# Modulation rows by twos, respread sums, and norms applied tile by tile in a two-block fp32 transformer kernel

### Which function is being tuned?

```python
def second_block(x, c, ...):
    mod = jnp.einsum('bd,lde->lbe', jax.nn.silu(c), ada_w) + ada_b[:, None]
    for i in range(DEPTH_2):                       # 2 layers
        sh_t, sc_t, g_t, sh_c, sc_c, g_c = [m[:, None] for m in jnp.split(mod[i], 6, axis=-1)]
        h = x * (1.0 + sc_t) + sh_t
        if i % N_MIXERS == 0:
            y = _dsa_mixer(h, ...)                 # index scores, top-k keys, attention over them
        else:
            y = _diff_mixer(h, ...)                # difference of two softmaxes
        x = _layer_norm(DN_ALPHA * x + (1.0 + g_t) * y, ln_g[i, 0], ln_b[i, 0])
        h = x * (1.0 + sc_c) + sh_c
        y = _sqrelu_mlp(h, mlp_w1[i], mlp_w2[i])   # 1024 -> 4096 -> 1024
        x = _layer_norm(DN_ALPHA * x + (1.0 + g_c) * y, ln_g[i, 1], ln_b[i, 1])
    return x
```

### Which lines change?

The 16 rows behind the final norm are loaded two at a time into two new buffers of two rows each; before, two buffers of one row. The counts of rows per unit in two projections of the first block are other ones. `dve_post` centres, scales and makes the low part tile by tile. The residual's rescaling (`dve_kept`) leaves `dve_post` and goes into the first pair of the differential attention and into units 1 to 8 of each MLP. TensorE takes three units abreast at the norms ahead of the MLPs and of the differential attention. `pe_turning` multiplies `ones` by the identity into a bank that nothing reads, ahead of the first units behind norms. `hi_ahead` at the start of the differential attention stands behind the copies of keys and queries.

```diff
+MOD_TWOS = (MLP_MODS - OUT_MODS) // 2
...
+        mod_two = [at(125.5 + 50 + 8 * x, f"mod_two{x}", [P, 2, D]) for x in range(2)]
...
+        def pe_abreast(pe, r, banks, pairs, ready):
+
+            pe.wait_ge(lo_done, RING * r + len(banks))
             for k in range(8):
                 ready(k)
-                for j in range(2):
-                    ins = product(j, (k,), bank(b + j), pairs[k:k + 1], start=(k == 0), stop=(k == 7))
+                for j, b in enumerate(banks):
+                    ins = product(j, (k,), bank(b), pairs[k:k + 1], start=(k == 0), stop=(k == 7))
                     if k == 7:
                         ins.then_inc(unit_done, 1)
...
+        def pe_turning(b, n):
+
+            for _ in range(n):
+                nc.tensor.matmul(bank(b, P), ones[:], ident[:], start=True, stop=True)
...
             pe_spread(pe, tl, 6, 6, 7)
+            pe_turning(3, 13)
 
         def out_mods(u):
 
-            return 0 if u == 0 else 2 if u >= 7 else 1
+            return 0 if u in (0, 15) else 2 if u in (2, 4, 6) or u >= 8 else 1
...
-            for x in range(2):
-                modulation(OUT_MODS + x, x)
-            n = OUT_MODS + 2
+
+            def modulation_two(q):
+
+                n = OUT_MODS + 2 * q
+                if q >= 2:
+                    sp.wait_ge(modx_used, n - 2)
+                sp.dma_start(mod_two[q % 2][:], w_modr[n:n + 2].rearrange("c p d -> p c d")).then_inc(
+                    mod_landed[q % 2], 16)
+
+            for q in range(2):
+                modulation_two(q)
             for u in range(RING + 3, 4 * RING):
                 weights(R_DSA_IN + u // RING, u % RING)
-                for x in range(2):
-                    if n < MLP_MODS:
-                        modulation(n, n % 2)
-                        n += 1
+                if u - RING - 1 < MOD_TWOS:
+                    modulation_two(u - RING - 1)
...
-            hi_ahead(act, *unit_at(1, 0, 0))
             key_out(0)
             query_out(0)
+            hi_ahead(act, *unit_at(1, 0, 0))
+            value_out(0)
+            exponentials(0)
             hi_ahead(act, *unit_at(1, 0, 1))
-            exponentials(0)
+            flipped(0)
             hi_ahead(act, *unit_at(1, 0, 2))
-            value_out(0)
-            flipped(0)
...
+            inverse = bank(7 if which == 0 else 6)
             for k in range(KC):
-                v.tensor_tensor(xk(k), xk(k), bank(6 if which == 0 else 1), ALU.subtract)
-            dve.drain()
...
+                v.tensor_tensor(xk(k), xk(k), bank(6 if which == 0 else 1), ALU.subtract).then_inc(centred, 1)
+                if k == 0:
+                    if (layer, which) == (0, 1):
+                        dve_modulated(dve, layer, which)
+                    dve.wait_ge(sums_done, tl["mean"] + 1)
+                if k >= 2 and not last:
+                    dve_low(dve, tl, rhk, rlk, k - 2, T)
+                dve.wait_ge(centred, tl["cen"] + k + 1)
+                dve_scale(dve, tl, xk, k, T, inverse)
...
+            if not last:
+                for k in range(KC - 2, KC):
+                    dve_low(dve, tl, rhk, rlk, k, T)
+
+        def dve_kept(dve, c, b, k):
+
+            nc.vector.scalar_tensor_tensor(xk(k), xk(k), col("ln_g", c + k), bank(b), ALU.mult, ALU.mult)
             dve.drain()
...
+            nc.vector.tensor_scalar(xk(k), xk(k), col("ln_b", c + k), ALPHA, ALU.add, ALU.mult)
...
+            def kept(p, n):
+                for k in (2 * n, 2 * n + 1):
+                    if p == 0:
+                        dve_kept(dve, 8, 6, k)
...
                 normalised(u)
+                kept(p, 0)
...
                                     ALU.subtract).then_inc(L["hl"], 1)
+                    if i == 0 and 1 <= n <= KC:
+                        dve_kept(dve, 16 * a, 7, n - 1)
...
+                dve.wait_ge(mod_landed[n % 2], 16 * (OUT_MODS // 2 + n // 2 + 1))
                 for x in range(2):
                     m = tl["mod"]
-                    if m == OUT_MODS:
-                        dve.wait_ge(crow_in, 64)
-                    dve_mod(dve, m % 2, m // 2 + 1, MODX[:, m:m + 1], crow2)
+                    row = mod_two[n % 2][:, x, :]
+                    v.scalar_tensor_tensor(row, row, 1.0, crow2[:], ALU.mult, ALU.mult,
+                                           accum_out=MODX[:, m:m + 1]).then_inc(modx_used, 1)
...
-            pe_fresh(pe, tl, R_DIFF, 2, main)
-            vals(0, 0)
+            pe_fresh(pe, tl, R_DIFF, (2, 3, 7), main)
             scores(0)
-            vals(0, 4)
...
                     if i == 0 and n == 0:
-                        pe_fresh(pe, tl, r0, 0, main)
-                    elif i or n > 1:
+                        pe_fresh(pe, tl, r0, (0, 1, 2), main)
+                    elif i or n > 2:
...
+            pe_turning(6, 14)
...
+                        pe_turning(7, 28)
...
+            pe_turning(6, 28)
...
+            pe_turning(5, 13)
             pe_diff(pe, tl)
```

More of the change, by code:

```diff
@@ L435, in pe_unit, with pe_pair, pe_fresh @@
             return product(j, range(8), bank(b), pairs, start, stop)
-        def pe_pair(pe, r, b, pairs, ready):
-            pe.wait_ge(lo_done, RING * r + 2)
+        def pe_abreast(pe, r, banks, pairs, ready):
+            pe.wait_ge(lo_done, RING * r + len(banks))
             for k in range(8):
                 ready(k)
-                for j in range(2):
-                    ins = product(j, (k,), bank(b + j), pairs[k:k + 1], start=(k == 0), stop=(k == 7))
+                for j, b in enumerate(banks):
+                    ins = product(j, (k,), bank(b), pairs[k:k + 1], start=(k == 0), stop=(k == 7))
                     if k == 7:
                         ins.then_inc(unit_done, 1)
-        def pe_fresh(pe, tl, r, b, pairs):
+        def pe_pair(pe, r, b, pairs, ready):
+            pe_abreast(pe, r, (b, b + 1), pairs, ready)
+        def pe_fresh(pe, tl, r, banks, pairs):
             def ready(k):
@@ L451, in ready @@
                 pe.wait_ge(norm_lo, tl["lo"])
-            pe_pair(pe, r, b, pairs, ready)
+            pe_abreast(pe, r, banks, pairs, ready)
         def act_squares(act, tl, src, n, w, ready=None):
@@ L578, in dve_centre @@
                 nc.vector.tensor_tensor(src(k), src(k), rinv[:], ALU.subtract).then_inc(centred, 1)
+            tl["cen"] += KC
             dve.drain()
@@ L653, in pe_spread @@
             unfold4(inverse, rinv[:, 3 * P:4 * P]).then_inc(sums_done, 1)
-            tl["cen"] += final + 3
+            tl["cen"] += final + 3 + KC
             tl["made"] += KC
@@ L1637, in dve_post @@
             tl["mean"] += 3
+            tl["cen"] += final + 3
+            inverse = bank(7 if which == 0 else 6)
             for k in range(KC):
-                v.tensor_tensor(xk(k), xk(k), bank(6 if which == 0 else 1), ALU.subtract)
-            dve.drain()
[L1641 to L1653, removed]
-                dve.drain()
-                for k in range(KC):
-                    v.tensor_scalar(X[:, k, :], X[:, k, :], col("ln_b", c + k), ALPHA, ALU.add, ALU.mult)
+                v.tensor_tensor(xk(k), xk(k), bank(6 if which == 0 else 1), ALU.subtract).then_inc(centred, 1)
[7 more added lines that the diff above has]
+                dve_scale(dve, tl, xk, k, T, inverse)
+            tl["cen"] += KC
+            tl["mean"] += 1
+            if not last:
[3 more added lines that the diff above has]
+            nc.vector.scalar_tensor_tensor(xk(k), xk(k), col("ln_g", c + k), bank(b), ALU.mult, ALU.mult)
+            dve.drain()
+            nc.vector.tensor_scalar(xk(k), xk(k), col("ln_b", c + k), ALPHA, ALU.add, ALU.mult)
         def bias_block(dve, a, p, m, b):
@@ L1751, in dve_diff @@
                 normalised(u + 1)
+                kept(p, 1)
                 if more:
@@ L1755, in dve_diff @@
                 normalised(u + 2)
+                kept(p, 2)
                 if p:
@@ L1758, in dve_diff @@
                 normalised(u + 3)
+                kept(p, 3)
                 if more:
@@ L1780, in row_mod @@
                 if n < MODX_N:
-                    dve_mod(dve, n % 2, n // 2 + 1, MODX[:, n:n + 1], crow3)
+                    dve_mod(dve, n % 2, (n - MOD_TWOS) // 2 + 1, MODX[:, n:n + 1], crow3)
                 tl["mod"] += 1
@@ L2170, in _ @@
                 lo_ahead(dve, R_DSA_IN + n // 4, n % 4)
+                if n == 0:
+                    dve.wait_ge(crow_in, 64)
+                dve.wait_ge(mod_landed[n % 2], 16 * (OUT_MODS // 2 + n // 2 + 1))
                 for x in range(2):
                     m = tl["mod"]
-                    if m == OUT_MODS:
-                        dve.wait_ge(crow_in, 64)
-                    dve_mod(dve, m % 2, m // 2 + 1, MODX[:, m:m + 1], crow2)
+                    row = mod_two[n % 2][:, x, :]
+                    v.scalar_tensor_tensor(row, row, 1.0, crow2[:], ALU.mult, ALU.mult,
+                                           accum_out=MODX[:, m:m + 1]).then_inc(modx_used, 1)
```

(11 more changed lines are left out.)

### What did one profiled run look like?

One profiled execution on the slowest core, in us unless ns is written; L12 is line 12 of the kernel. 1 busy time (PEld: TensorE's weight loads), 2 busy tenths in 40 slices (PEclk: granted clock), 3 DMA queues, 4 the chain that ended last, 5 costly groups with the idle time before them and its releaser, 6 DMA issues.

```text
span 3371.3 us, 44837 instructions
## 1 busy us (share of the span) xinstructions
PE 3150.0 (93%) x15685; PEld 2578.4 (76%) x15685; DVE 2470.2 (73%) x4554; ACT 1436.3 (43%) x2461; POOL 253.1 (8%) x237
## 2 busy tenths in 40 slices
PE   7998899989889999999999996898999899889998
PEld 4785556779889999999988874656888666578886
DVE  5998995779989968888888876866656666564344
ACT  5336664343334444444444453463323256543232
POOL 0000000000001023333322100000000000000000
PEclk9999999999999999999999998999999999999999
DMA  6242224633346789999999939312566422123232
GB/s 240 94 149 68 84 76 137 214 105 125 123 162 200 218 309 363 363 359 362 364 383 373 363 110 195 121 39 90 185 188 199 151 74 78 55 71 100 94 100 75
DMA packets 150568, 603.33 MB, mean 179 GB/s; under 512 B 16076, under 2 KB 25420, under 8 KB 133102
## 3 DMA queue, kind: packets, MB, share of 16 engines
q1 hardware_dynamic: 98208, 363.13, 31.3%
q0 software_dynamic: 34528, 207.11, 17.1%
q10 hardware_dynamic: 17646, 30.64, 3.5%
HBM read 549.95 MB, written 50.86 MB: 178 GB/s over the span
## 4 chain that ended last, share of the span: by engine, by line
PE 67%; DVE 20%; ACT 3%; DVEq 3%; issue 3%; DMA 3%; PEld 0%; ACTq 0%; PEldq 0%; SPq 0%; POOL 0%; POOLq 0%
PE ps L424 15%; PE ps L425 14%; PE ps L426 14%; PE ps L2712 5%; PE ps L2713 5%; PE ps L2711 5%; DVE w_lo L407 3%; DMA mod_in<-w_modr 2%; DVE mod_in L1450 2%; DVE nmax L1956 1%; DVE f_sb L1891 1%; DVE A L2082 1%; PE ps L2748 1%; ACT w_hi L402 1%; DVE Pm L1964 1%
## 5 line engine op out<-in xcount | busy, mean ns | idle before, releaser
L424 PE MATMUL ps<-RH,w_hi 128*128 128x512 f32 (+1 forms) x2464 | 928.7, 377 | 60.8 <-DVE RL L529 39.4
L407 DVE TENSOR_TENSOR w_lo<-raw,w_hi 128x1024 fp32r<-128x1024 f32 x535 | 655.1, 1225 | 358.9 <-ACT w_hi L402 345.6
L425 PE MATMUL ps<-RL,w_hi 128*128 128x512 f32 (+1 forms) x2464 | 913.1, 371 | 0.0
L426 PE MATMUL ps<-RH,w_lo 128*128 128x512 f32 (+1 forms) x2464 | 912.8, 370 | 0.0
L402 ACT ACTIVATE w_hi<-raw 128x1024 fp32r<-128x1024 f32 x535 | 564.7, 1056 | 599.5 <-PE ps L426 386.6
L424 PEld LDWEIGHTS ps<-RH,w_hi 128*128 128x128 f32 x2464 | 469.0, 190 | 143.0 <-issue 68.4
L425 PEld LDWEIGHTS ps<-RL,w_hi 128*128 128x128 f32 x2464 | 469.4, 190 | 59.5 <-issue 2.2
L426 PEld LDWEIGHTS ps<-RH,w_lo 128*128 128x128 f32 x2464 | 468.4, 190 | 58.7
L2713 PE MATMUL ps<-w_hi,WL 128*128 128x512 f32 x768 | 300.0, 391 | 0.0
L2712 PE MATMUL ps<-w_lo,WH 128*128 128x512 f32 x768 | 299.8, 390 | 0.0
L2711 PE MATMUL ps<-w_hi,WH 128*128 128x512 f32 x768 | 299.0, 389 | 0.0
(11 more groups left out here) (389 smaller groups left out, 4195.1 us busy)
## 6 DMA issues: line engine op xcount, KB each, us to landing
raw<-w_all SPq DMA_DIRECT2D x536, 512.0 KB, 3.8
mod_in<-w_modr SPq DMA_DIRECT2D x128, 512.0 KB, 4.3
peer_gate_scratch<-Gs POOLq DMA_DIRECT2D x12, 2048.0 KB, 12.1
GL<-peer_gate_scratch POOLq DMA_DIRECT2D x32, 768.0 KB, 7.3
act_scratch<-act_out ACTq DMA_DIRECT2D x72, 192.0 KB, 2.3
act_in<-act_scratch POOLq DMA_DIRECT2D x18, 768.0 KB, 9.2
mod_up<-w_mods SPq DMA_DIRECT2D x4, 2048.0 KB, 18.7
Tb<-bias_row_scratch POOLq DMA_DIRECT2D x32, 256.0 KB, 3.1
```

The costliest lines, as they stand in the source:

```text
L407: nc.vector.tensor_tensor(w_lo[j][:], raw[j][:], w_hi[j][:].bitcast(F32), ALU.subtract).then_inc(lo_done, 1)
L424: nc.tensor.matmul(out_ap, w_hi[slot][:, k, :], rh, start=start and x == 0, stop=False)
L425: nc.tensor.matmul(out_ap, w_hi[slot][:, k, :], rl, start=False, stop=False)
L426: last = nc.tensor.matmul(out_ap, w_lo[slot][:, k, :], rh, start=False, stop=stop and x == n - 1)
```

### What were the times without the change?

| what | number |
|---|---|
| time, median of 3 (range) | 3374.35 us (3369.84 to 3380.05) |
| profiled execution, its time | 3372.93 us |
| profiled span | 3371.3 us |
| TensorE busy | 3150.0 us (93%) |
| VectorE busy | 2470.2 us (73%) |
| ScalarE busy | 1436.3 us (43%) |
| mean granted TensorE clock, full is 1 | 0.973 |
| TensorE waits for `RL` at first units of a norm, in total | 39.4 us, 6 times, longest 7.9 |
| TensorE waits in the index scores (L2802) for ScalarE | 28.4 us, longest 26.1 |
| bias table to DRAM (5120 KB, issued at 2054.99), to landing | 54.7 us |
| DMA in slices between 2020 and 2055 us | mostly 260 to 330 GB/s |
| DMA in slices after the bias table's issue | 101 to 106 GB/s |
| chain in the out projection: three waits for `mod_in` | 5.36, 4.76 and 5.05 us |
| granted clock, 690 to 700 us (first units behind a norm) | 0.80 |
| granted clock, 2300 to 2330 us (norm ahead of the first MLP) | 0.83 |

### What was predicted before the run?

With TensorE busy 93% of the span, only its waits or lower-clock stretches could pay. Terms 22 + 16 + 12 + 3 + 4 = 57 us, a few taken off for overlap, gave 3320 us, range 3306 to 3342.

### Faster or slower?

Change in run time: -1.3%.

The changed kernel took 3330.47 us (median of 4 runs, 3328.37 to 3331.79) beside 3375.65 us for the kernel before in the same runs: 45.2 us less, ratio 0.9867 with a 95% interval of 0.985 to 0.9884.

What follows compares the result with a forecast made beforehand.

Steps and rivals of the forecast that it cites:

- the first mechanism: Behind the final norm: four modulation rows in flight, the last issued before the bias transfer; reciprocal starts near 2055, 22 us saved.
- the prediction's own rival: Top-k loop: the bias transfer meets its weights, four pay 15.5 us more, 62 us, giving 3380 us; chance of slower 0.02.
- 8 us for each MLP norm: MLP norms: residual's 4.61 + 3.26 us leave VectorE's path before the next weight split; 8 us, twice, 16 us in all.
- the predicted 2336: First MLP's norm: TensorE's fourth unit was to start near 2336 instead of 2344.25.
- centring inside the loop: Norms: centring each tile in the loop costs VectorE about what centring ahead did, so the norm ends no earlier.
- the term most off: Differential attention: second keys 14 us earlier, 2 us given back by the residual inside the first pair; 12 us saved.
- The scores were to come 9 us earlier: Before the differential attention: the scores at 2718.50 were to come 9 us earlier.
- the values' 5 us: Differential attention: the values' 5 us were to be hidden, part of the second keys coming 14 us earlier.
- the 2 us allowed for the residual in the first pair: Differential attention: the residual's operations inside the first pair were to give 2 us back.
- The respread sums: Out projection: respread sums were to take about 3 us from it.
- Keeping the clock up: Ahead of three norms: keeping TensorE's granted clock up was to save about 4 us.
- the last norm gains nothing: At the last norm: nothing was to change.

### Why was the prediction right, and where its terms were off?

The forecast was 3320 us with a range of 3306 to 3342, from a sum of 57 us; measured were 3330.47 us, 45.2 us less than before. The direction and the first mechanism held; the sum was 12 us too high, most of it at the differential attention. Two causes make the result: the modulation rows, about 20 us, and the norms with what stands behind them, about 18. Of the 41.2 us between the profiled spans, 23.5 lie ahead of the sums of the first MLP's norm and 17.8 in the three stretches from one later norm's sums to the next.

**The first cause: the modulation rows behind the final norm.** The prediction said 22 us, since VectorE had work for 30 us in a stretch of 57 and stood still between the rows for their transfers; with the rows by twos the transfers would set the time, 34 us. With the rows by twos alone the kernel before took 3355.85 us instead of 3375.67: 19.8 us, and from the first sums of the rows to the reciprocal behind them were 33.1 us. The step was right. In the trace of the changed kernel the reciprocal behind the rows starts at 2051.13 us instead of 2077.76. Some 3 us were given back by the prediction's own rival: the bias table's store now meets the weights of the top-k loop. The prediction had priced that at four waits of 15.5 us, one behind the other. Four loads were indeed slow, 19.6, 18.9, 18.3 and 14.9 us, but they ran beside each other, and each was issued some four steps ahead of its use: VectorE stood still 3.28 us for the first and not at all for the others. The price of a slow transfer is what is left of it when its buffer is needed.

The gain is not merely the last row's wait of 19.84 us beside the bias table. With that store held back and the rows still one by one, the kernel took 3363.11 us, 12.6 us less than before; the other rows' waits of 4 to 5 us stayed.

**The second cause: the norms, and in them the residual's 16 operations.** With these put back at the end of each norm, and all the rest of the change in place, the kernel took 3350.11 us, 19.6 us more than 3330.47, and every norm's stage was as long as before (372.21 us from the first MLP's norm to the next norm; 371.83 before, 364.98 changed). The reason: TensorE's fourth unit needs a weight split that VectorE does only behind the residual, and TensorE waited 4.92 us for it and went on at half clock.

The prediction gave 8 us for each MLP norm, the residual's 4.61 + 3.26 us taken whole off the start of TensorE's fourth unit. The changed kernel's stretches are 6.85 and 6.83 us shorter, but not for that reason alone, and that the size came so near is in part luck. Before, TensorE had hardly to wait for the split behind the residual; it was itself late (sums, first matmul, fourth unit):

```profile
2313.75 0.29 DVE L1626 TENSOR_SCALAR rinv<-ps 128x128 f32<-128x128 f32 x1 [1.31 <-PE ps L594]
...
2324.55 0.77 PE L424 MATMUL ps<-RH,w_hi 128*128 128x512 f32 x1 [6.77 <-DVE RL L529]
...
2344.25 0.50 PE L424 MATMUL ps<-RH,w_hi 128*128 128x512 f32 x1 [1.09 <-DVE w_lo L407]
```

The residual taken out by itself frees that 1.09 us: with it moved alone, the MLPs' stretches were 1.2 us shorter. The rest of the 6.8 us is the first tile, which comes 3.4 us earlier (7.4 us behind the sums instead of 10.8), and the clock, about 2 us: without the filling multiplications these stretches were 2.0 and 2.3 us longer. The prediction had the clock in a term of its own, and the earlier tile at nothing. With all this in place, 24 groups of three matmuls take 0.68 us each, 16.3 us in all, and the fourth unit begins 23.7 us behind the norm's sums instead of 30.5; the predicted 2336 was 22.2 us behind them.

The prediction also said that centring inside the loop lets the norm end no earlier, since VectorE's work stays the same. VectorE's last low part did start nearly as late, 18.5 us behind the sums and 20.0 before. But that is the wrong end of the norm: TensorE's three groups for a tile take 2.0 us and the low parts come about every 1.7 us, so TensorE is the slower one and the first tile counts. With all tiles centred ahead, and the rest of the change in place, the kernel took 3346.42 us, 15.9 us more; the first tile came 3.4 us later at the norm ahead of the first MLP, and TensorE, which had then idled for 3.88 us in spite of the filling, began at half clock.

What the third unit beside the first two is worth is not shown: no run takes it away alone. An estimate from the rows at the norm ahead of the first MLP: with two units abreast TensorE would follow the last low part, done at 2309.4 us, by two groups and a whole unit, 6.8 us, and come to the fourth unit 2.3 us later than it did.

The move of the residual and the earlier tile do not add up; each needs the other. The residual moved alone, in the kernel before, brought 11.3 us (3363.88 us); the other parts without it, nothing at the norms. Whichever is missing, the other wait takes over: without the move, VectorE's split is last; without the early tile, TensorE starts late and at half clock.

**The differential attention was the term most off.** Predicted were 12 us; the stretch went from 297.47 to 293.36 us, 4.1 less. Two steps were mis-sized. The scores were to come 9 us earlier and the values' 5 us to be hidden, so the second keys 14 us earlier. The scores came 7.2 us earlier: TensorE is busy with the three units until 2680.5 us, 5 us behind the norm, and the filling there held up its first matmul, which came 9.2 us behind the sums (7.4 without the filling). From the scores to the second keys there were 4.8 us instead of 8.2, so 3.5 of the values' 5 us were hidden; the second keys came 10.7 us earlier. Then more than the 2 us allowed for the residual in the first pair were lost: the values' first products are only 6.4 us earlier (69.6 us behind the sums before, 63.2 after):

```profile
2755.15 2.16 PE ps L2397 x8
```

```profile
2718.40 2.16 PE ps L2434 x8
```

In between, the second keys begin at a granted clock of 0.50 (their first 4.9 us) and the residual's operations stand in the chain. How the rest splits is open: with the rows by twos alone, which touches nothing there, this stretch took 300.55 us, so single traces differ by 3 us here. With the residual moved alone it was 5.6 us shorter, so what the other parts add here is not shown.

**The small terms.** The respread sums were to bring 3 us, and no run has them alone. The reciprocal behind the out projection started at 681.23 us before and at 681.68 after. But in the traces of all eight kernels it started at 681.2 to 683.8 us in the four without the respread and at 679.4 to 681.7 in the four with it, 1.9 us earlier on average, with 2 to 3 us between traces of a kind; so some 2 us are likely and not shown. The waits for rows went from the out projection's chain, but a weight's load of 6.91 us stands in the chain in the projection ahead of it. Keeping the clock up was put at 4 us; without the filling multiplications the changed kernel took 3337.66 us, 7.2 us more, of which 4.3 show in the profiles: a term that was too small. That the last norm gains nothing was right: from its sums to the end of the span it took 16.8 us before and 16.9 after.

The rows alone (19.8 us), the residual put back (19.6) and the filling left out (7.2) come to 46.6 us, near the measured 45.2; as the parts depend on each other, that is a check on the size and no more.

### What carries over to other kernels?

Where several things stand ahead of one start (here the order of the norm's operations, the number of units fed from it, the work behind it), one of them moved alone shows little, since the next takes over as the last: try them together and take them away one by one. Before an operation is taken off a chain, look how long the engine behind it really waits for it: here 1.09 us, where the operations took 7.9. Ask of a tile loop who is slower, producer or consumer: here it was the consumer, and the first tile's time counted. For transfers, hold the bytes against the whole stretch: more rows in flight brought 19.8 us, moving the colliding transfer out of the way 12.6.

### What did the runs show of the hardware that was not expected?

The granted clock after a pause, at the norm ahead of the first MLP: after 0.49 us of idling (and `pe_turning` before it) the first matmuls took 0.47 and 0.40 us, and the granted clock of the next 4.4 us was 1.00; with all tiles centred ahead, after 3.88 us of idling and `pe_turning` before it, they took 0.77 and 0.63 us, and with the residual put back, after 4.92 us of idling behind three busy units, 0.80 and 0.63 us, the clock of the next 4 us being 0.50 in both. The Trainium skill ("TensorE: Matmul & The Clock Gate", "What's actually happening") says that the array's clock is gated by how busy it has lately been; these rows agree, with 0.63 against 0.39 us for a record.

The bias table's store, 5120 KB from 16 partitions, took 54.2 us to land in the changed kernel, and while it ran four weight loads of 512 KB took 14.9 to 19.6 us, where the median of all is 3.6. The changed kernel's transfers between 2000 and 2100 us, by issue (KB each, median us to landing):

```profile
raw<-w_all SPq DMA_DIRECT2D x12, 512.0 KB, 6.3
mod_two<-w_modr SPq DMA_DIRECT2D x6, 1024.0 KB, 5.7
bias_row_scratch<-brow ACTq DMA_DIRECT2D x1, 5120.0 KB, 54.2
```

The Trainium skill ("DMA: Bandwidth & Descriptors", "Queues, rings and completion order") says that an engine serves its queues in turn, packet by packet. By that a load on another queue is slowed, not shut out; these loads, slowed to 14.9 to 19.6 us and landed while or just after the store ran, agree. Holding the store back moved the collision from the rows to the weights (19.41 us in the kernel with the store held back) and did not remove it.
